# In every step of a fused attention layer, the other matmuls go between the next pair's logits and this pair's products

### What is the reference?

```python
u = x * (1 + scale) + shift                      # from silu(c) @ w_ada + b_ada
qa, ka, va, ga, qb, kb, vb, gb = split(u @ w_in) # widths 512,128,128,512, 4 x 512
oa = window_gqa(qa, ka, va, sink, rel_bias) * silu(ga)   # 8 heads of 64, window of 128
# full attention, 4 heads, two maps of 64 each, v of 128:
p = softmax(qh_m @ kh_m.T / 8 + bias)            # m = 0, 1
ob = rms_norm((p[0] - lam * p[1]) @ vh) * (1 - lambda_init) * silu(gb)
y = layer_norm(ALPHA * x + gate * (concat(oa, ob) @ w_out))
```

### What was edited?

Until now the filler stood ahead of the products only in the first step of a tile and in 'loc' steps. Now it does so in every step. No instruction is added or taken away, and no other engine's program is touched.

```diff
                     st = steps[n]
                     if n + 1 < N:
                         logits(n + 1)
-                    ahead = st.first or st.kind == 'loc'
+                    ahead = True
                     if not ahead:
                         products(n)
                     for u, part in filler[n]:
                         piece(u, part)
                     if ahead:
                         products(n)
```

### What did one profiled run look like?

One profiled execution on the slowest core, in us unless ns is written; L12 is line 12 of the kernel. 1 busy time (PEld: TensorE's weight loads), 2 busy tenths in 40 slices (PEclk: granted clock), 3 DMA queues, 4 the chain that ended last, 5 costly groups with the idle time before them and its releaser, 6 DMA issues.

```text
span 3221.4 us, 76829 instructions; the slowest of 8 cores (3210.6 to 3221.4 us)
## 1 busy us (share of the span) xinstructions
PE 2864.9 (89%) x30560; PEld 1838.0 (57%) x30560; DVE 1256.8 (39%) x2458; ACT 2379.2 (74%) x2303; POOL 322.7 (10%) x408
## 2 busy tenths in 40 slices
PE   6669989889898989879999999999999889889885
PEld 6545555555555556546665665655665555555552
DVE  0022444453534344453445444255222443142344
ACT  0037877878787878768887888877888777868882
POOL 3020001000011000120011111011000000020011
PEclk9889999999999999999999999999999999989998
DMA  9466225132333223233244333343532122142222
GB/s 236 52 160 120 82 75 127 33 83 63 86 81 83 81 77 78 45 134 114 108 126 133 114 114 108 126 129 124 125 117 61 68 81 69 49 153 68 71 71 94
DMA packets 123452, 315.80 MB, mean 98 GB/s; under 512 B 46048, under 2 KB 72032, under 8 KB 101216
## 3 DMA queue, kind: packets, MB, share of 16 engines
q1 hardware_dynamic: 72160, 272.07, 24.1%
q0 software_dynamic: 50944, 38.81, 9.7%
HBM read 286.72 MB, written 62.92 MB: 109 GB/s over the span
## 4 chain that ended last, share of the span: by engine, by line
PE 67%; ACT 10%; issue 8%; DVE 7%; DMA 1%; POOL 0%; DVEq 0%; ACTq 0%; POOLq 0%; SPq 0%
PE ps_psB L1096 25%; PE ps_psA L1057 15%; PE ps_psC L1130 8%; ACT sb_PT L1211 7%; PE ps_psC L1139 6%; PE ps_psC L1167 5%; PE ps_psC L684 5%; ACT sb_PT L1209 2%; DVE sb_PT L1312 1%; ACT sb_PT L1199 1%; DVE sb_PT L1299 1%; DMA sb_WX<-w_in 1%; DVE sb_PT L1330 1%; PE ps_psC L1148 1%; PE ps_psA L1046 1%
## 5 line engine op out<-in xcount | busy, mean ns | idle before, releaser
L1096 PE MATMUL ps_psB<-sb_VA,sb_PT 128*128 128x129 bf16 x16384 | 1109.0, 221 | 17.7 <-DVE sb_PT L1330 13.6
L1096 PEld LDWEIGHTS ps_psB<-sb_VA,sb_PT 128*128 128x128 bf16 x16384 | 937.1, 98 | 302.0 <-issue 294.5
L1209 ACT ACTIVATE sb_PT<-ps_psA,sb_cfar 128x1024 bf16<-128x1024 f32 x640 | 712.9, 1114 | 252.8 <-PE ps_psA L1057 249.8
L1057 PE MATMUL ps_psA<-sb_QT,sb_KT 64*128 64x512 bf16 x4096 | 703.1, 383 | 108.3 <-ACT sb_PT L1211 88.3
L1211 ACT ACTIVATE sb_PT<-ps_psA,sb_cfar 128x1024 bf16<-128x1024 f32 x640 | 710.8, 1111 | 0.0
L1209 ACT ACTIVATE sb_PT<-ps_psA,sb_farS 128x1024 bf16<-128x1024 f32 x384 | 427.9, 1114 | 158.8 <-PE ps_psA L1057 158.3
L1057 PEld LDWEIGHTS ps_psA<-sb_QT,sb_KT 64*128 64x128 bf16 x4096 | 201.9, 93 | 540.9 <-issue 478.6
L1211 ACT ACTIVATE sb_PT<-ps_psA,sb_farS 128x1024 bf16<-128x1024 f32 x384 | 426.0, 1109 | 0.0
L1199 ACT ACTIVATE sb_PT<-ps_psA 128x1536 bf16<-128x1536 f32 (+1 forms) x96 | 137.6, 1433 | 127.4 <-PE ps_psA L1046 127.4
L1139 PE MATMUL ps_psC<-sb_UR,sb_WX 128*128 128x512 bf16 (+1 forms) x880 | 217.7, 378 | 13.2 <-DVE sb_GT L1259 4.3
L1130 PE MATMUL ps_psC<-sb_UR,sb_Wqg 128*128 128x512 bf16 x752 | 197.9, 389 | 16.1 <-DVE sb_QT L1252 14.4
(11 more groups left out here) (113 smaller groups left out, 2173.2 us busy)
## 6 DMA issues: line engine op xcount, KB each, us to landing
sb_UR<-uts SPq DMA_DIRECT2D x89, 1024.0 KB, 4.9
sb_UR<-utp SPq DMA_DIRECT2D x49, 1024.0 KB, 4.9
sb_XBF<-xs POOLq DMA_DIRECT2D x64, 256.0 KB, 9.2
uts<-sb_UR SPq DMA_DIRECT2D x16, 1024.0 KB, 8.1
sb_Z<-xp SPq DMA_DIRECT2D x32, 512.0 KB, 5.9
yp<-sb_Z SPq DMA_DIRECT2D x32, 512.0 KB, 3.0
sb_WA<-w_ada SPq DMA_DIRECT2D x8, 1536.0 KB, 17.0
ot<-sb_OS SPq DMA_DIRECT2D x96, 128.0 KB, 1.7
```

Source lines behind the costliest of these rows:

```text
L1057: ins = pe.matmul(out=psA[:, s * 1024 + m * 512:s * 1024 + (m + 1) * 512], lhsT=KT[m * 64:(m + 1) * 64, pos * 128:(pos + 1) * 128], rhs=QT ...
L1096: ins = pe.matmul(out=psB[:, o:o + 129], lhsT=PT[n % 2][:, c0:c0 + 128], rhs=VA[:, pos * 130:pos * 130 + 129], start=(st.first and s == 0 ...
L1209: act.activation(out=PT[n % 2][:, 0:1024], in_=psA[:, 0:1024], func=AF.Exp, bias=bias).then_inc(S['xa'], 1)
```

### How fast was the old version?

| | before |
|---|---|
| median of 3 runs | 3229.14 us (3223.97 to 3472.84) |
| profiled execution, its own time | 3222.94 us |
| its span, slowest core | 3221.4 us (cores 3210.6 to 3221.4) |
| PE busy | 2864.9 us, 89% |
| ACT busy | 2379.2 us, 74% |
| DVE busy | 1256.8 us, 39% |
| POOL busy | 322.7 us, 10% |
| PE share of the chain that ended last | 67% (ACT 10%, issue 8%, DVE 7%) |

### What happened to the run time?

Change in run time: +1.6%.

The kernel after takes 3280.22 us (median of 4 runs, 3277.8 to 3459.74) against 3227.82 us for the kernel before, taken with it. The ratio is 1.0164, 95% interval 1.0141 to 1.0187: the change costs about 53 us. The medians are of all executions, while every ratio leaves out those in which the cores of a die were granted a lower clock than the others and took longer. The range of 3255 to 3380 us holds it; the likeliest case, slower by over 2%, did not come about.

The account below looks back on a forecast made before the run. TensorE was taken to bound the main steps, with added waits of filler for psC. 3229 + 60 (near steps) + 60 (gate units) - 25 (given back) = about 3320 us, range 3255 to 3380.

Parts of the forecast that it names:

- the likeliest case: Whole kernel: slower by over 2%, chance 0.70, with 3320 us predicted.
- Ordinary steps are neutral: Main steps with a plain copy out of psC: the copy stays hidden in either order, no cost.
- Near steps hand psC over late: Near steps: VectorE copies psC after the bias factors, filler waits about 0.55 us, perhaps 110 times: 60 us.
- Gate units hand it over late: After gate units: psC waits for tanh and VectorE pass, about 0.8 us, some 80 of 95 times: 60 us.
- 25 us are given back: Taken off: products' waits for bias factors, 13.6 us at most, and new waits where TensorE waits for ScalarE anyway.
- the part that was named: Products' waits for the bias factors, which come back: 13.6 us at most, within the 25 us taken off.
- The sum of +91 us: Whole kernel: 60 plus 60 less 25 us added to 3229 us, given as about 3320 us.
- The other side that was named: Gate units and near steps: engines ahead or no new unit, only a third of waits arise: 3255 us; within 2%, 0.27.

### Why was the prediction right in direction and mechanism and nearly twice too large?

The main cause of the measured outcome: with the filler ahead of the products, TensorE, which takes its instructions in order, stands at filler that waits for psC, while products that are ready stand behind it. This happens where psC is emptied late. Shown: with the products put first again after gate units and in near steps alone, and the filler left ahead everywhere else, the time ratio to the kernel before was 1.0006 (0.9989 to 1.0022), against 1.0164 (1.0141 to 1.0187) for the full change. The Trainium skill, in "PSUM — Partial Sum Buffer", section "Engine vs sequencer instructions", says that the queues of ScalarE, VectorE and GpSimd are strict FIFOs and that TensorE's matmuls start in program order. The traces agree: in a near step of the kernel after, the products had their operands at 456.44 us and started only at 458.05, after the filler, which itself had waited 0.74 us.

- *Ordinary steps are neutral, since one set of logits and one of products stand between two pieces in either order.* Right. In 374 steps that are not near, filler takes over psC from a unit without tanh; they differ by -1.7 us in sum (core 0, as all sums over steps here).
- *Near steps hand psC over late, because the copy stands behind the bias factors and these behind the second exponential: 110 times 0.55 us, 60 us.* The mechanism is right: with VectorE alone made to copy first, TensorE's order untouched, 34 us came back (ratio 1.0059), and with TensorE's order put back in near steps alone 24 us (ratio 1.0090). The term was mis-sized. The steps of this kind are 86 (15 more are gate hand-overs), and they added 31.9 us: the filler waited 0.74 us in the step that was read, but only 48 of them lost more than 0.15 us. Where the bias factors touch only the first half of the step (23 steps), they need not wait for the second exponential, and these added nothing in sum.
- *Gate units hand it over late, because the tanh comes after the second exponential: 80 times 0.8 us, 60 us.* About half of that, 33.4 us. The wait for one was near where it occurs (mostly 0.92 us lost, with a wait of 1.01), though the rows that it was read from add up to 0.70 and not 0.8: 451.89 us, the end of the second exponential, with 0.60 and 0.68 is 453.17, against logits that end at 452.47. The count was the step that failed. Of the 95 gate units 80 are indeed followed at once by new filler, but 10 of these stand in 'loc' steps, the steps of the windowed attention, where the filler was ahead before too. Of the other 70, 36 followed a unit with both pieces in one step, and only the 34 with a single piece lost their time: 30.2 us, against 3.2 for the 36. A step with both pieces keeps TensorE busy until long after the second exponential, so the tanh starts at once and is over in time:

```profile
658.18 0.60 ACT L1217 ACTIVATE sb_TH<-ps_psC 128x512 f32<-128x512 f32 x1 [0.28 <-PE ps_psC L1139]
658.87 0.61 PE L1057 MATMUL ps_psA<-sb_QT,sb_KT 64*128 64x512 bf16 x4
658.88 0.69 DVE L1259 SCALAR_TENSOR_TENSOR sb_SGa<-sb_TH,ps_psC 128x512 bf16<-128x512 f32 x1 [3.33 <-ACT sb_TH L1217]
...
659.72 1.89 PE L1139 MATMUL ps_psC<-sb_UR,sb_WX 128*128 128x512 bf16 x8 [0.24 <-DVE sb_SGa L1259]
```

  The wait is 0.24 us instead of 1.01, and such a hand-over takes no longer than before (median 3.57 us both times). With the products first again after gate units alone the kernel took 3241.76 us, ratio 1.0066: 32 us back, where the full change has 1.0164.
- *25 us are given back.* 15.0 us were, over all other steps (6.8 to 18.3 over the eight cores). The products' waits for the bias factors, 11.5 us before, fell to 2.2, so most of the part that was named came back.
- *The sum of +91 us (its terms add up to 95), and slower by over 2% at 0.70.* The sum was 1.7 times the measured 53 us, and the result of 1.64% falls on the near side of the 2%: the likeliest case did not come about. The other side that was named, waits that arise only in a part of the hand-overs because engines are ahead or no unit follows, is what thinned them out, though not to a third: some 65 of the 120 us arose. Counting the hand-overs from the plan of the filler, with the pieces that each step holds, would have shown it.

### What carries over to other kernels?

- When work is reordered on an engine that takes its instructions in order, ask of each instruction moved forward when its buffer comes free, and behind what else the engine that frees it stands. A mean time between two uses is no answer, as the rare cases carry the loss: here 156 of 1120 steps, the 70 gate and 86 near hand-overs, held all of it.
- Mending the engine that releases late can be worth more than the order of the engine that waits: copying psC out ahead of the bias factors brought 34 us back, while the product order in near steps, undone, brought 24. It has to cost nothing there: a tanh moved ahead of an exponential shortened TensorE's waits for psC and delayed the exponential, and the kernel took 24 us more.
- A loss of 0.9 us for one case is to be multiplied by the cases in which the engines stand as in the one that was read; read one of each kind from the timeline first.

### What was not expected of the hardware's timing?

- Moving the tanh of every gate unit, 0.60 us each, between the two exponentials of a step made the kernel 24 us slower, where 16 us faster were expected. It costs by what it waits for rather than by its own length: ScalarE's idle time before the 95 of them rose from 15.7 us to 76.0.
- The same kind of step differs from trace to trace and core to core where nothing of it was changed: the 96 'loc' steps, compared with the kernel before, differ by -5.8 to 3.6 us over the eight cores of the changed kernel. The 70 gate hand-overs added 33.2 to 33.4 us on the same cores. A sum over steps of one core tells apart only what is larger than that spread.
